# Sixteen pieces of the differential queries and keys made in the rounds of the first norm

**Trace summary.** One profiled execution on the slowest core, in us unless ns is written; L12 is line 12 of the kernel. 1 busy time (PEld: TensorE's weight loads), 2 busy tenths in 40 slices (PEclk: granted clock), 3 DMA queues, 4 the chain that ended last, 5 costly groups with the idle time before them and its releaser, 6 DMA issues.

```text
span 2930.2 us, 65973 instructions; the slowest of 8 cores (2899.7 to 2930.2 us)
## 1 busy us (share of the span) xinstructions
PE 2773.6 (95%) x24016; PEld 1656.5 (57%) x24016; DVE 1343.2 (46%) x3294; ACT 1251.5 (43%) x1705; POOL 590.4 (20%) x1074
## 2 busy tenths in 40 slices
PE   5899989999999999999978999899999999999998
PEld 3345568775444448448544455787744444674583
DVE  4744437675336221221677553476633452112237
ACT  4245569995223110220452665799922231102114
POOL 4510002222102110110356100122211021001113
PEclk9878999999999999999999999999999999999999
DMA  8332632224434775676763424422143467656752
GB/s 186 80 76 57 99 44 46 46 49 58 38 42 120 103 98 69 83 96 88 175 167 80 99 65 77 54 48 48 34 63 38 80 117 92 88 71 90 107 86 115
DMA packets 350700, 239.79 MB, mean 82 GB/s; under 512 B 153650, under 2 KB 323762, under 8 KB 350388
## 3 DMA queue, kind: packets, MB, share of 16 engines
q0 software_dynamic: 230240, 113.00, 31.1%
q1 hardware_dynamic: 120148, 122.58, 16.2%
HBM read 290.84 MB, written 33.55 MB: 111 GB/s over the span
## 4 chain that ended last, share of the span: by engine, by line
PE 81%; DVE 7%; issue 3%; DMA 3%; ACT 3%; POOL 2%; DVEq 0%; SPq 0%; ACTq 0%; POOLq 0%
PE ps L509 60%; PE ps L731 6%; PE ps L655 4%; PE ps L703 4%; PE ps L677 2%; PE ps L631 2%; PE ps L574 1%; ACT pt L955 1%; PE ps L553 1%; DMA wslot<-w_lat 1%; DVE odf L1220 1%; DVE odn L1253 1%; POOL fstat L1424 1%; DVE odf L1232 1%; DMA omT<-omn 1%
## 5 line engine op out<-in xcount | busy, mean ns | idle before, releaser
L509 PE MATMUL ps<-h2T,wslot 128*128 128x512 bf16 x2816 | 610.1, 379 | 0.0
L962 ACT ACTIVATE pt<-ps 128x1024 bf16<-128x1024 f32 x544 | 511.9, 1067 | 41.7 <-PE ps L703 35.3
L509 PEld LDWEIGHTS ps<-h2T,wslot 128*128 128x128 bf16 x2816 | 275.1, 98 | 329.0
L509 PE MATMUL ps<-hT,wslot 128*128 128x512 bf16 x1792 | 424.0, 386 | 0.0
L1002 ACT ACTIVATE sg<-ps 128x512 f32<-128x512 f32 x176 | 105.1, 597 | 634.9 <-PE ps L509 634.9
L731 PE MATMUL ps<-V,pt 128*128 128x129 bf16 x4352 | 326.9, 222 | 32.5 <-DVE odf L1220 22.4
L955 ACT ACTIVATE pt<-ps 128x1024 bf16<-128x1024 f32 (+1 forms) x320 | 272.1, 894 | 198.7 <-PE ps L655 157.4
L1314 DVE TENSOR_TENSOR hid<-ps,sg 128x512 bf16<-128x512 f32 x176 | 121.6, 691 | 416.5 <-PE ps L509 416.5
L509 PE MATMUL ps<-wslot,hid 128*128 128x256 bf16 x2816 | 308.1, 273 | 0.0
L731 PEld LDWEIGHTS ps<-V,pt 128*128 128x128 bf16 x4352 | 256.6, 99 | 69.0 <-issue 40.5
L509 PEld LDWEIGHTS ps<-wslot,hid 128*128 128x128 bf16 x2816 | 275.5, 98 | 32.7
(11 more groups left out here) (151 smaller groups left out, 3399.5 us busy)
## 6 DMA issues: line engine op xcount, KB each, us to landing
wslot<-w_ffn_gate POOLq DMA_DIRECT2D x44, 512.0 KB, 6.2
wslot<-w_ffn_up POOLq DMA_DIRECT2D x44, 512.0 KB, 8.0
wslot<-w_ffn_down POOLq DMA_DIRECT2D x16, 1408.0 KB, 12.4
xsA<-x SPq DMA_DIRECT2D x32, 512.0 KB, 10.0
xsD<-x SPq DMA_DIRECT2D x32, 512.0 KB, 3.7
y<-ys SPq DMA_DIRECT2D x32, 512.0 KB, 2.6
scr<-stg SPq DMA_DIRECT2D x24, 512.0 KB, 3.1
rtab<-rope_tabs SPq DMA_DIRECT2D x32, 256.0 KB, 4.3
```

Source lines behind the costliest of these rows:

```text
L509: ins = e.matmul(out, lhsT=lh, rhs=rh, start=i == 0, stop=i == n - 1)
L962: e.activation(out=p[:], in_=pair(r), func=AF.Exp, scale=SC_D).then_inc(back[r], 1)
```

**Timings so far.**

| | before |
|---|---|
| median of 3 runs | 2926.98 us (2925.78 to 3181.41) |
| profiled execution: its time | 2931.75 us |
| profiled execution: span of the slowest core (core 4) | 2930.2 us |
| spans of all cores | 2899.7 to 2930.2 us |
| mean granted TensorE clock, cores 0 to 7 | 0.989 0.989 0.990 0.989 0.979 0.979 0.991 0.991 |
| busy: TensorE, VectorE, ScalarE, GpSimd | 2773.6, 1343.2, 1251.5, 590.4 us |
| share of the chain that ended last: TensorE, VectorE, ScalarE, DMA | 81%, 7%, 3%, 3% |

**Computes.**

```python
h = rmsnorm(x, attn_norm[i])
proj = jnp.einsum('bsd,dc->bsc', h, w_in[i])
dq, dk, dv, cq, ckv, kr, ga, gb = jnp.split(proj, IN_SPLIT_POINTS, axis=-1)
dq = apply_rope(dq.reshape(B, S, 2 * DIFF_HEADS, DIFF_HEAD_DIM), DIFF_ROT_DIM, ROPE_THETA)
dk = apply_rope(dk.reshape(B, S, 2 * DIFF_HEADS, DIFF_HEAD_DIM), DIFF_ROT_DIM, ROPE_THETA)
...
od = diff_attention(dq[0], dq[1], dk[0], dk[1], dv, lam)
od = rmsnorm(od, diff_subln[i]) * (1.0 - lam_init)
out_a = jnp.einsum('bsc,cd->bsd', od.reshape(B, S, DIFF_HEADS * DIFF_V_DIM), w_o_diff[i])
q = jnp.einsum('bsr,rc->bsc', rmsnorm(cq, q_norm[i]), w_uq[i])
...
kv = jnp.einsum('bsr,rc->bsc', rmsnorm(ckv, kv_norm[i]), w_ukv[i])
...
om = mla_attention(q_nope, q_rope, k_nope, k_rope, v_mla)
out_b = jnp.einsum('bsc,cd->bsd', om.reshape(B, S, MLA_HEADS * MLA_V_DIM), w_o_mla[i])
merged = jax.nn.sigmoid(ga + b_gate[i, 0]) * out_a + jax.nn.sigmoid(gb + b_gate[i, 1]) * out_b
```

**Patch.** The first four blocks j of "nr" (16 pieces) are computed by TensorE in `pe_al`, one in each round from the fifth to the twentieth, into PSUM bank 6. ScalarE copies them, in the round after, into four buffers `stgx` (two of them new, in the place where `omT` stands later), and they are stored to the scratch before the rotary parts are loaded. Their weights have a buffer `wn0` of their own; GpSimd issues its load before the rounds in the first sequence, and in the third round in the second, after the stores of y. The load of `pe_r`'s weights moves from before the rounds into the seventh to ninth. The transposes of the norm's tiles, which alternated between banks 6 and 7, all use bank 7. `pe_mla` is left with 32 pieces: eleven, eleven and ten in its first three quarters, where there were sixteen in each. The loads of the other weights take the freed slots in a new order.

```diff
@@ -160,10 +160,11 @@
         junkA = at("junkA", R0 + 134144, [128, D], BF16)
         junkL = at("junkL", R0 + 136192, [128, 640], BF16)
         krT = at("krT", R0 + 165376, [128, SQ], BF16)
-        lamt = at("lamt", R0 + 65536, [128, 4, 64], F32)
-        lprod = at("lprod", R0 + 66560, [128, 2, 64], F32)
-        btmp = at("btmp", R0 + 68608, [128, D], F32)
-        bhi = at("bhi", R0 + 72704, [128, D], BF16)
+        lamt = at("lamt", R0 + 81920, [128, 4, 64], F32)
+        lprod = at("lprod", R0 + 82944, [128, 2, 64], F32)
+        bhi = at("bhi", R0 + 141568, [128, D], BF16)
+        btmp = at("btmp", R0 + 83968, [128, D], F32)
+        wn0 = at("wn0", R0 + 73728, [128, 8, 512], BF16)
 
         rs = [at("rs%d" % i, R0 + 81920 + 4096 * i, [128, SQ], BF16) for i in range(4)]
         rtmp = [[at("rtmp%d%d" % (k, i), R0 + 115712 + 8192 * i + 2048 * k, [128, 512], F32) for k in range(4)]
...
@@ -178,6 +179,7 @@
         KD = [KT[0], KT[2]]
         QD = [(QT[0], QT[1]), (QT[2], QT[3])]
         stg = [at("stg%d" % i, R0 + o, [128, SQ], BF16) for i, o in enumerate((61440, 161280))]
+        stgx = [stg[0], stg[1]] + [at("stgx%d" % i, R0 + 65536 + 4096 * i, [128, SQ], BF16) for i in range(2)]
         V1 = at("V1", R0 + 81920, [128, 8320], BF16)
         V2 = at("V2", R0 + 144384, [128, 8448], BF16)
         Vm = V2[:].rearrange("p (t h d) -> p t h d", t=16, h=8)
...
@@ -308,11 +312,10 @@
             plan_load(("lat", s), 1, 0)
             plan_load(("mla", s), 3, 1)
             plan_load(("r0", s), 3, 2)
-            plan_load(("n", s, 0), 1, 0)
-            plan_load(("n", s, 1), 2, 2)
-            plan_load(("n", s, 2), 1, 0)
+            plan_load(("n", s, 1), 2, 0)
+            plan_load(("n", s, 2), 1, 2)
+            plan_load(("vd", s, 0), 1, 1)
             plan_load(("vd", s, 1), 1, 2)
-            plan_load(("vd", s, 0), 1, 1)
             for j in range(8):
                 plan_load(("c", s, j), 4, j % 3)
             rest = [("wo", s, nh) for nh in range(2)]
...
@@ -411,14 +414,14 @@
             n = len(STM)
             per = n // 4
             fill = {}
-            nr = [("nr", j, tb) for j in range(12) for tb in range(NB)]
+            nr = [("nr", j, tb) for j in range(4, 12) for tb in range(NB)]
             for p in range(4):
                 if p < 3:
-                    mine = nr[16 * p:16 * p + 16]
+                    mine = nr[11 * p:11 * p + 11]
                     items = []
                     for tb in range(NB):
-                        items += [("kn", p + 1, tb), mine[2 * tb], ("qn", p + 1, tb), mine[2 * tb + 1]]
-                    items += mine[8:]
+                        items += [("kn", p + 1, tb), ("qn", p + 1, tb), mine[tb]]
+                    items += mine[4:]
                 else:
                     items = [("vd", 0, t) for t in range(NT)]
                 for j, it in enumerate(items):
...
@@ -515,7 +518,7 @@
                 for i in range(NT + 4):
                     if i < NT:
                         T = s * 3 * NT + i
-                        b = 6 + i % 2
+                        b = TRP
                         use(("nA", s, i), b)
                         e.wait_ge(n_hn, T + 1)
                         out = bk(b).bitcast(BF16)
...
@@ -555,6 +558,13 @@
                                            stop=c == 7)
                         ins.then_inc(full[r], 1)
                         w_last[("lat", s)] = B.at[("lat", s, t)][:2]
+                    if i >= 4:
+                        j, tb = (i - 4) % 4, (i - 4) // 4
+                        if i == 4:
+                            e.wait_ge(d_wn0, 16 * (s + 1))
+                        use(("nr", s, j, tb), 6)
+                        group(bk(6), [(wn0[:, c, j * 128:(j + 1) * 128], hT[:, c, tb * 512:(tb + 1) * 512])
+                                      for c in range(8)], full[6])
 
             def pe_r(s):
                 wr, wq, wk = parts(("r0", s), (3, 256), (8, 256), (8, 256))
...
@@ -927,7 +937,16 @@
                                      func=AF.Copy).then_inc(back[b], 1)
                     if i + 2 < NT:
                         square_a(s, i + 2)
-                    if i >= 4:
+                    if i >= 5:
+                        j, tb = (i - 5) % 4, (i - 5) // 4
+                        if i == 5:
+                            if s:
+                                e.wait_ge(q_y, s * NT)
+                                for u in range(2):
+                                    e.wait_ge(d_y[u], 16 * 8 * s)
+                        b = filled(("nr", s, j, tb))
+                        e.activation(out=stgx[j][:, tb * 512:(tb + 1) * 512], in_=bk(b), func=AF.Copy).then_inc(back[b], 1)
+                    if 4 <= i < NT + 4:
                         t = i - 4
                         b = filled(("vm", s, t))
                         e.activation(out=Vm[:, t, :, 0:64], in_=bk(b).rearrange("p (h d) -> p h d", h=8),
...
@@ -1163,10 +1182,7 @@
                     _, j, tb = what
                     b = filled(("nr", s, j, tb))
                     if tb == 0:
-                        if j >= 2:
-                            e.wait_ge(d_stg[j % 2], 16 * (6 * s + j // 2))
-                        elif j == 1 and s:
-                            e.wait_ge(f_out, 32 * s)
+                        e.wait_ge(d_stg[j % 2], 16 * (5 * s + (j - 2) // 2))
                     e.tensor_copy(out=stg[j % 2][:, tb * 512:(tb + 1) * 512], in_=bk(b)).then_inc(back[b], 1)
                 else:
                     _, g, t = what
...
@@ -1447,8 +1463,16 @@
                 T = s * 3 * NT + t
                 rstd_of(nstat, 4 * (T % 16), n_sq, T + 1, n_rstd)
 
+            def load_n0(s):
+                if s:
+                    e.wait_ge(q_y, s * NT)
+                    e.wait_ge(d_y[0], 16 * 8 * s)
+                    e.wait_ge(d_y[1], 16 * 8 * s)
+                e.dma_start(out=wn0[:], in_=wview(w_qc_d)[:, :, 256:768]).then_inc(d_wn0, 16)
+
             def pool_al(s):
                 nonlocal own
+                wr, wrq, wrk = parts(("r0", s), (3, 256), (8, 256), (8, 256))
                 for i in range(NT + 2):
                     if i >= 2:
                         t = i - 2
...
@@ -1466,6 +1490,15 @@
                                         op=ALU.add).then_inc(l_kr, 1)
                     if i + 2 < NT:
                         of_x(s, i + 2)
+                    if s and i == 2:
+                        load_n0(s)
+                    if 6 <= i < 9:
+                        out, src = ((wr, wview(w_uqr_d)), (wrq, wview(w_qc_d)[:, :, 0:256]),
+                                    (wrk, wview(w_kc_d)[:, :, 0:256]))[i - 6]
+                        if i == 6 and s:
+                            b, n = w_last[loads[("r0", s)][2]]
+                            e.wait_ge(full[b], n)
+                        e.dma_start(out=out, in_=src).then_inc(wfull[2], 16)
 
             def gone(key):
                 b, _, n = B.at[key]
...
@@ -1505,8 +1538,8 @@
                     of_x(s, 0)
                     of_x(s, 1)
                 load(("mla", s), (wqn, wview(w_uqn_d)), (wkn, wview(w_kn_d)), (wv, wview(w_v_d)))
-                wr, wrq, wrk = parts(("r0", s), (3, 256), (8, 256), (8, 256))
-                load(("r0", s), (wr, wview(w_uqr_d)), (wrq, wview(w_qc_d)[:, :, 0:256]), (wrk, wview(w_kc_d)[:, :, 0:256]))
+                if s == 0:
+                    load_n0(s)
                 pool_al(s)
                 e.wait_ge(l_kr, s * NT + NT)
                 gone(("lt", s, NT - 1))
...
@@ -1518,14 +1551,11 @@
                     if g == 1:
                         load(("n", s, g), (wn[:, :, 0:256], wview(w_qc_d)[:, :, 768:1024]),
                              (wn[:, :, 256:512], wview(w_kc_d)[:, :, 256:512]))
-                    elif g == 0:
-                        load(("n", s, g), (wn, wview(w_qc_d)[:, :, 256:768]))
                     else:
                         load(("n", s, g), (wn, wview(w_kc_d)[:, :, 512:1024]))
 
-                load_n(0)
+                load_n(1)
                 pool_r(s)
-                load_n(1)
                 load_n(2)
 
                 def load_vd(g):
...
@@ -1695,9 +1725,17 @@
                 for i in range(4):
                     r0 = 32 if i % 2 else 64
                     e.dma_start(out=KT[i][r0:r0 + 32, :], in_=krT[64:96, :]).then_inc(d_kr, 16)
-                for ti in range(8):
+                e.wait_ge(c_dve, 3)
+                for ti in range(3):
+                    load_tab(s, ti)
+                for j in range(4):
+                    gone(("nr", s, j, 3))
+                    to_scratch(s, j, j // 6, 2 + j % 6, stgx[j], d_stg[j] if j < 2 else d_stx[j - 2])
+                for ti in range(3, 8):
                     load_tab(s, ti)
                 e.wait_ge(r_o, 24 * (s + 1))
+                for j in range(2):
+                    e.wait_ge(d_stx[j], 16 * (s + 1))
                 load_qr(s, 0)
                 load_qr(s, 1)
```

(12 more changed lines are left out.)

**After the run.** The edit hardly moved the run time (+0.47%).

| | before | after |
|---|---|---|
| ratio of the times after to before | | 1.0047, 95% interval 1.0034 to 1.0060 |
| the same in us, at 2926.55 us before | | +13.8 (+10.0 to +17.6) |
| profiled execution: its time | 2931.75 us | 2936.78 us |
| profiled execution: span of the slowest core | 2930.2 us | 2935.2 us |
| spans of all cores | 2899.7 to 2930.2 us | 2910.3 to 2935.2 us |

The kernel became slower by half a per cent. The plain median of the nine executions after is 2985.08 us, because several ran at a lowered TensorE clock, as some of the kernel before did too; the ratio leaves these out, on both sides.

The account below looks back on a forecast made before the run. The prediction took TensorE to set the pace in the attention over the latents and to become the limit of the norm's rounds. Its terms, -49 + 32 + 8 = -9 us, gave 2918 us, range 2895 to 2944 us.

Parts of the forecast that it names:

- The work that leaves the attention over the latents: Attention over the latents, both sequences: taking 16 of 48 pieces away removes 59 us, of which 49 us come off.
- bare steps: Attention over the latents: steps left without filler matmuls wait for ScalarE, with two score buffers; 5 us lost per sequence.
- pieces at a clock of 0.81: Attention over the latents, first sequence: pieces that ran at this lowered clock add about 4 us to the removed time.
- The longer rounds: First norm's rounds: with the pieces TensorE becomes the limit, 5.4 us against 4.36; 16 us per sequence, 32 us in all.
- the four last rounds: End of the first norm's rounds, where TensorE drained with gaps: the pieces add about 3 us together.
- The weights: Fifth round, second sequence: TensorE stands 8 us for the pieces' weights; in the first they have most of a wait to land.
- The price of a hole: Rounds of the second sequence: TensorE's stand for the pieces' weights was counted as its length alone, 8 us.
- The tables: Rotary stage, between rounds and attention over the latents: the prediction has no term for waits on rotary tables.
- The strongest way to the other side: Rounds: weights land over 20 us late in both sequences and GpSimd's issues stretch rounds; about 2950 us, no chance of its own.

**Why the prediction was wrong.**

It forecast a small gain, 2918 us, as a sum of three terms; the kernel became 13.8 us slower. The main cause of the measured outcome is two waits for data which the rearrangement made: TensorE stands for the pieces' own weights in both sequences, and VectorE stands for the rotary tables. With the pieces multiplying weights that had already landed, 21 us came back; with the tables issued ahead of the new stores, 14 us; with both, the kernel ran at 0.9924 of the time before, 22 us faster. The kernels without the wait for the weights put other numbers into four blocks, so they price the wait; none was run whose own weights land in time. The move itself would be a gain, and the two waits are more than that gain.

- The work that leaves the attention over the latents (forecast 49 us net of 59): the size held, the mechanism in part. On six cores at full clock it became 22.3 and 20.7 us shorter, 43 us together, where 16 pieces of 1.73 us are 27.7 us per sequence. The forecast said that bare steps would give about 5 us back to the wait for ScalarE; 5.4 and 7.0 us were given back, but not by that wait alone. TensorE's waits for exponentials ahead of the scores grew by 1.8 to 2.4 us in the first sequence and by 2.4 to 3.8 us in the second. In the second sequence this attention also began at a lower clock: its first ten microseconds had 32 to 54 matmuls at a granted clock of 0.51 to 0.67, where the kernel before had 60 to 73 at 0.84 to 1.00. That the sum came near 5 us is partly luck. The 4 us that were added for pieces at a clock of 0.81 were not there for most cores: only two of eight had it.
- The longer rounds (forecast 32 us): the mechanism held, the size was half too large. TensorE became the limit of the round, 20.00 of 20 us, and with the waits for the weights taken away the rounds were 10.3 and 11.1 us longer than before, 21 us. With one matmul per piece in place of eight a round went back to 4.36 us, so it is the matmuls and nothing that came with them. The forecast took 3.7 us as TensorE's need in a round, from 16.93 busy of 20 us. A full round takes 5.22 us, and less the 1.73 us of the piece that is 3.5 us: the busy time overstated the need. Twelve rounds at 0.86 us more are 10.3 us, which leaves 0 to 0.8 us for the four last rounds, for which 3 us had been added.
- The weights (forecast 8 us, in the second sequence alone): this step failed. The forecast said that in the first sequence the weights had the wait for the latents' weights to land in. They are issued behind these and behind three other loads, at 16.0 us, and took 40.3 us to land, at 56.3 us; the fifth round was ready at 46 us, and TensorE stood 10.5 us (core 2; the median of six cores is 10.6). The trace of before had the number: half as large a load in a like place took 39.0 us there. The DMA engines were about full (busy share 0.9 and more from 20 to 40 us), with the tiles of x coming through the other queue. The Trainium skill, DMA: Bandwidth & Descriptors, section Queues, rings and completion order, says that each DMA engine takes turns between the queues that have work for it; by that an early issue is no early landing, and the trace agrees: 1 MB took 40.3 us beside x and the other weights, and 16.0 us in the second sequence with less ahead of it. The wait there was 4.8 to 9.0 us over six cores, median 6.4, near the 8 us of the forecast.
- The price of a hole (forecast: the time stood): too small. Taking the wait away shortened the rounds by 14.9 and 9.3 us, where the waits themselves were 10.6 and 6.4 us. Two things were added. TensorE's clock fell to 1.2 GHz while it stood, and the first piece behind the hole took 3.57 us in place of 1.73. The Trainium skill, TensorE: Matmul & The Clock Gate, section HAM oscillation — how this bites in real kernels, describes a wait for DMA after which the next matmuls run cold; the trace agrees, with a clock of 0.52 in the hole and 0.63 in the six microseconds behind it. And four of the six cores stood another 2.2 to 3.6 us in the first sequence for the weights of the MLA values, issued just ahead of the pieces' weights; with the pieces on weights that had landed, these four stood 0 to 0.8 us there. That wait also varies between executions, so this part is not shown to come from the change. Both sequences together, the wait cost 24 us of stage time, three times the forecast.
- The tables (forecast nothing): this step was missing. The diff showed it. SyncE issues in program order, and two things were put ahead of the tables: a wait for VectorE's constants, needed because a constant's buffer now lies under the third table, and four stores of 2 MB, ahead of the fourth table. The first cost 3.5 us, in the first sequence alone, on all eight cores. The stores never stood waiting for the last pieces: they went out within 0.2 us of the tables ahead of them. Their issue took 2 to 5 us of SyncE, and the first table behind them took 11.0 and 15.5 us to land on core 2, where the median table of the kernel before took 4.2 us. The stage from the last latent tile to the first score grew by 5.8 and 7.8 us; with the tables ahead of the stores and two of them ahead of the wait, it fell to 52.6 and 48.4 us in the kernel that also had no hole, from 59.1 and 56.9. The forecast looked at what moved on TensorE and GpSimd and at no queue besides.
- The strongest way to the other side, as forecast, was weights over 20 us late in both sequences and rounds stretched by the issues on GpSimd, 2950 us. The cause was half named: late weights in both sequences, by 10.6 and 6.4 us. GpSimd's issues had no part: with one matmul per piece in place of eight, the rounds went back to 4.36 us with these issues still in them.

Put together by stages: -43 for the attention, +21 for full rounds, +24 for the weights, +15 for the tables, that is +17 us, beside 13.8 us by the ratio; the stages behind gave some 2 us. What the forecast had for these was -49, +32, +8 and 0.

How the loss at the tables divides is shown for the second sequence, where the wait for the constants holds nothing: between the kernel whose pieces use landed weights and the one that also has the tables first, the stage's median over six cores fell from 54.6 to 48.4 us, so 6.2 us there are the stores'. In the first sequence the same two kernels have 59.8 and 52.6 us, and of these 7.2 us at most 3.5 are the constants'.

What stays open: the exact share of the two in the first sequence, as no kernel was run with one of them alone. Nor does any run show why the second sequence's attention begins at a lower clock.

**What to carry to other kernels.**

When work is moved ahead, its data must be there earlier too: take the landing time of a load of that size at that place from the trace, and set it against the moment at which an in-order engine first asks for it. Then go through every queue that the diff touches, the one that only issues transfers as well, and ask what now stands ahead of each old item; a store put before a load need not wait for anything to delay it, since 2 MB of stores ahead of a table made it take 11 to 15 us to land. A stage in which the engine is 85% busy has little room: a piece put there cost half its time (0.86 of 1.73 us), so the move is worth only what the old place gives back beyond that.

**What the runs showed of the hardware.**

A wait of TensorE costs more than its length: 10.5 us without matmuls ended with the clock at the lower level, and the first eight matmuls took 3.57 us in place of 1.73. It was so on all eight cores and in both sequences: behind waits of 4.8 to 11.6 us the first eight matmuls took 3.05 to 3.57 us.

Two cores of one die (4 and 5) were granted 0.81 of the clock for about 160 us in the profiled execution of the kernel before, between 117 and 279 us; a piece took 2.10 us there in place of 1.73. The other six cores of the same execution did not have it, and two of these, 6 and 7, are of the same die. It made the slowest core's span of before about as long as that of after, and hid the difference until the other cores were compared. In the profiled execution of the kernel with the tables ahead of the stores and nothing else changed, cores 2, 3, 6 and 7 were granted 0.80 to 0.81 between 200 and 400 us, and cores 0, 1, 4 and 5 were granted 0.98 to 0.99.
